# RMS normalisation of the attention branch: one mean square per query and head, spread by a copy and transposes

## The chip, the cores and the metric

The kernel runs on one core of a Trainium2 chip. Its time is the device time of one execution in microseconds (us), and the figure compared is the median over several runs. The engines of the core work side by side, each in the order of its own program, and wait for each other only through semaphores: PE (TensorE) does matmuls and transposes, DVE (VectorE) and ACT (ScalarE) work on elements, POOL (GpSimd) does the same on SBUF only, and SP issues most of the transfers. PEld is the loading of weights into PE, which runs beside its matmuls.

## The reference, cut to what matters

One layer of a decoder with three branches. Branch A is a differential attention with four heads of 64 output columns for 1024 prompt queries. Its output is normalised for each query and head, multiplied by a gain and by a gate, and put with branches B and C through `w_out`:

```python
def rms_norm(x, g):
    xf = x.astype(jnp.float32)
    y = xf * lax.rsqrt(jnp.mean(xf * xf, axis=-1, keepdims=True) + RMS_EPS)
    return (y * g.astype(jnp.float32)).astype(x.dtype)

def merge_branches(x, a_core, b_core, c_core, ga, gb, gc, lam_init, subln_g, w_out, ln_post):
    ...
    a = (rms_norm(a_core, subln_g) * (1.0 - lam_init)).reshape(n, t, W_A) * jax.nn.silu(ga)
    ...
    y = jnp.concatenate([a, b, c], axis=-1) @ w_out
    return x + rms_norm(y, ln_post)
```

The change touches only `rms_norm(a_core, subln_g)` of the 1024 prompt queries.

## The kernel before

The kernel has three stages. The first projects the input through `w_in` and works on a small sample group meanwhile. The second does the prompt attention in 64 units: eight heads (0 to 3 are branch A, 4 to 7 branch C), and for each head eight blocks q of 128 queries; unit u is head u // 8, block u % 8, and its width is 128 (q + 1) keys. The third multiplies the mixed branches by `w_out`.

The second stage is a software pipeline over u, written out by hand on each engine. In its iteration u, PE computes `scores(u + 1)`, then `attend(u - 2)` (L1857, 2 records for each of q + 1 blocks), then `turn(u - 1)` (the transposes of the probabilities, L1841, one record for each block), and after that whatever else is due in that iteration. DVE does `mask_scores(u)` (L1440) and then `probs(u - 1)` (L1456), ACT `exps(u)` (L1018), `core_evac(u - 2)` (L1039) and `pt_evac(u - 1)` (L1029). So a unit goes from PE to DVE to ACT to DVE to PE (`turn`) to ACT (`pt_evac`) to PE (`attend`).

Scores lie in two halves of PSUM that take turns. The list `ITEMS` fixes the order of everything that uses them: scores, the gates of branch B, and the items of the normalisation. Item i may be written when item i - 2 has been read (`keep_free`): a score item counts as read by `score_read` (after DVE's L1440), another one by `item_read` (ACT).

The normalisation is done twice, for the heads 0 and 1 (p = 0, tile `qa0`) and 2 and 3 (p = 1, tile `qa1`). A tile has the 128 columns of two heads on its partitions and the 1024 queries along its free dimension. `NORM_AT = {47: 0, 55: 1}` gives the iteration of its first step, s:

- s: POOL squares the tile into `TMP[0]` (L824). For p = 1 it waits for the last step of p = 0 (`nrm_done`). SP loads the gate into `TMP[2]` (L672) under the same condition.
- s + 2: PE multiplies by `bones` (1/64 within each head's 64 by 64 block, L1881): two matmuls of 512 columns. Each of the 128 rows of the result holds the mean square of its head, so that 64 rows are equal.
- s + 3: ACT takes the square root of 128 x 1024 from PSUM into `TMP[1]` (L1072).
- s + 4 to s + 7: DVE takes the reciprocal in four parts of 256 columns (L1578).
- s + 7: DVE multiplies by the gain `gsub` and the tile (L1581).
- s + 8: DVE multiplies by the gate into the tile (L1586), `nrm_done`.

After unit 63 ACT and DVE split the mixed tiles into high and low parts (`mix_high`, L1098; L1603), the first two of which are `qa0` and `qa1`, and PE starts on `w_out` (L1921 to L1923). In the iterations 51 to 54 and 56 to 59 PE also does six matmuls of the sample group's output (L1899 to L1901) at the end of its iteration, and POOL's product for branch C stands in iteration 52 (L834).

Of the kernel before, what the change touches and what calls it, by code (L numbers as in the profile page):

```python
# [20 lines left out]
P = 128  # L21
S = 1024
# [23 lines left out]
ALU = mybir.AluOpType  # L46
# [81 lines left out]
for _u in range(-1, NU):  # L128
    if _u + 1 < NU:
        ITEMS += [("s", _u + 1, c) for c in range(2 if UNITS[_u + 1][0] < HA else 1)]  # L130
    for _i in range(4):
        if _u - 2 - _i in LRU_AT:
            ITEMS += [("gate", LRU_AT[_u - 2 - _i], _i)]
    if _u - 2 in NORM_AT:
        ITEMS += [("norm", NORM_AT[_u - 2], 0)]
ITEM_NO = {it: i for i, it in enumerate(ITEMS)}
NS_BEFORE = [sum(x[0] == "s" for x in ITEMS[:i + 1]) for i in range(len(ITEMS))]
SCORE_NO = {it: NS_BEFORE[i] - 1 for it, i in ITEM_NO.items() if it[0] == "s"}
OTHER_NO = {it: i - NS_BEFORE[i] for it, i in ITEM_NO.items() if it[0] != "s"}

GROUPS = [(u, g) for u, (h, q) in enumerate(UNITS) for g in range(2 if q >= 4 else 1)]
GROUP_NO = {x: i for i, x in enumerate(GROUPS)}
# [2 lines left out]
def build(nc, a, o):  # L145

    with ExitStack() as ctx:
        def sem(name):
            return ctx.enter_context(nc.semaphore(name))
# [3 lines left out]
        def at(name, shape, dt=F32):  # L153
            size = 4
            for n in shape[1:]:
                size *= n
            size = -(-size // 32) * 32
            t = nc.alloc_sbuf_tensor_at(name, shape, dt, offset=top[0])
            top[0] += size
            return t  # L160
# [121 lines left out]
        tail = rows[0][0:3, :]  # L282
        lam2 = at("lam2", [P, 2])
        neglam = at("neglam", [P, 1])
        eps = at("eps", [P, 1])
        ss = at("ss", [P, 16])
        rstd = at("rstd", [P, 16])
# [93 lines left out]
        split_done = sem("split_done")  # L381
        scored = sem("scored")
        score_read = sem("score_read")
        item_read = sem("item_read")
        exped = sem("exped")
        pd_done = sem("pd_done")
        turned = sem("turned")
# [60 lines left out]
        def keep_free(eng, it):  # L448

            i = ITEM_NO[it]  # L450
            if i >= 2:
                b = ITEMS[i - 2]
                if b[0] == "s":
                    eng.wait_ge(score_read, SCORE_NO[b] + 1)
                else:
                    eng.wait_ge(item_read, OTHER_NO[b] + 1)

        def score_bank(it):
            return flat[:, (ITEM_NO[it] % 2) * S:(ITEM_NO[it] % 2 + 1) * S]
# [29 lines left out]
        def _(sp):  # L489
# [157 lines left out]
            for u in range(NU + 1):  # L647
                h, q = UNITS[u] if u < NU else (8, 0)
                if u == UNITS.index((HA, 2)):

                    sp.wait_ge(scored, ITEM_NO["s", UNITS.index((HA, 1)), 0] + 1)
                    sp.wait_ge(split_done, 8)
                    sp.dma_start(v_c[:], nat_out["vc"]).then_inc(vc_nat_in, 16)
                if u == min(WO_AT) - 1:
                    load_wo(0)
                    load_wo(1)
                if u - 1 in WO_AT and WO_AT[u - 1] + 2 < KT:
                    load_wo(WO_AT[u - 1] + 2)
                if u - 11 in LRU_AT:
                    f = LRU_AT[u - 11]  # L660
                    sp.wait_ge(lru_in, f + 1)
                    sp.dma_start(TMP[1][:], gate_d[GATE_AT[f"gb{f}"]]).then_inc(gate_in, 16)
                    sp.wait_ge(lru_last, f + 1)
                    sp.dma_start(lr_p[0, 0, f * P:(f + 1) * P].unsqueeze(1), w1[:, 10, f:f + 1],
                                 allow_slow_non_contiguous=True).then_inc(misc_out, 16)
                if u in NORM_AT:
                    p = NORM_AT[u]
                    if p == 0:
                        sp.wait_ge(lru_h, 4)
                    else:  # L670
                        sp.wait_ge(nrm_done, 1)
                    sp.dma_start(TMP[2][:], gate_d[GATE_AT[f"ga{p}"]]).then_inc(norm_gate_in, 16)  # L672
                if u == MIX_C_AT - 4:
                    sp.wait_ge(lru_h, 4)
                    sp.dma_start(TMP[3][:], gate_d[GATE_AT["gc0"]]).then_inc(c_gate_in[0], 16)
                if u - 4 in NORM_AT and NORM_AT[u - 4] == 1:
                    sp.wait_ge(scored, ITEM_NO["norm", 1, 0] + 1)
                    sp.dma_start(TMP[0][:], gate_d[GATE_AT["gc1"]]).then_inc(c_gate_in[1], 16)

            sp.wait_ge(mix_c, 1)  # L680
# [157 lines left out]
        def _(act):  # L838
# [225 lines left out]
            def root_steps(u):  # L1064

                if u - 8 in LRU_AT:
                    act.wait_ge(lru_om, LRU_AT[u - 8] + 1)
                    act.activation(TMP[1][:, 0:S], TMP[1][:, 0:S], ACT.Sqrt).then_inc(lru_rt, 1)
                if u - 3 in NORM_AT:
                    p = NORM_AT[u - 3]  # L1070
                    act.wait_ge(scored, ITEM_NO["norm", p, 0] + 1)
                    act.activation(TMP[1][:, 0:S], score_bank(("norm", p, 0)), ACT.Sqrt, bias=eps[:, 0:1])\  # L1072
                       .then_inc(item_read, 1)

            def sample_last(u):

# [91 lines left out]
        def _(dve):  # L1168
# [370 lines left out]
            for u in range(NU + 1):  # L1539
                if u < NU:  # L1540
                    mask_scores(u)
                if u >= 1:
                    probs(u - 1)
                if u < NU:
                    sample_events(PSTEPS + 2 * u)
                    sample_events(PSTEPS + 2 * u + 1)
                sample_last(u)
                for part in range(2):
                    if u - part in LRU_AT:
                        conv(LRU_AT[u - part], part)  # L1550
                if u - 6 in LRU_AT:
                    f = LRU_AT[u - 6]

                    dve.wait_ge(item_read, OTHER_NO["gate", f, 3] + 1)
                    dve.scalar_tensor_tensor(out=TMP[2][:, 0:S], in0=TMP[2][:, 0:S], scalar=1.0, in1=TMP[0][:, 0:S],
                                             op0=ALU.add, op1=ALU.mult).then_inc(lru_xi, 1)
                if u - 7 in LRU_AT:
                    f = LRU_AT[u - 7]

                    dve.wait_ge(lru_a, 2 * f + 2)  # L1560
                    dve.wait_ge(lru_sq, f + 1)
                    dve.scalar_tensor_tensor(out=TMP[1][:, 0:S], in0=tile_of[f"xb{f}"][:, 0:S], scalar=1.0,
                                             in1=TMP[1][:, 0:S], op0=ALU.add, op1=ALU.mult).then_inc(lru_om, 1)
                if u - 10 in LRU_AT:
                    f = LRU_AT[u - 10]
                    h = tile_of[f"xb{f}"]

                    dve.wait_ge(lru_in, f + 1)
                    dve.tensor_tensor_scan(h[:, 0:S], TMP[3][:, 0:S], TMP[2][:, 0:S], 0.0, ALU.mult, ALU.add)\
                       .then_inc(lru_h, 1)  # L1570
                    dve.wait_ge(lru_h, f + 1)
                    dve.tensor_scalar(w1[:, 10, f:f + 1], h[:, S - 1:S], 0.5, None, ALU.mult).then_inc(lru_last, 1)
                for i in range(4):
                    if u - 4 - i in NORM_AT:
                        p = NORM_AT[u - 4 - i]
                        part = TMP[1][:, i * 256:(i + 1) * 256]
                        dve.wait_ge(item_read, OTHER_NO["norm", p, 0] + 1)
                        link(dve.reciprocal(part, part))  # L1578
                if u - 7 in NORM_AT:
                    p = NORM_AT[u - 7]  # L1580
                    link(dve.scalar_tensor_tensor(out=TMP[1][:, 0:S], in0=TMP[1][:, 0:S], scalar=gsub[:, 0:1],  # L1581
                                                  in1=tile_of[f"qa{p}"][:, 0:S], op0=ALU.mult, op1=ALU.mult))
                if u - 8 in NORM_AT:
                    p = NORM_AT[u - 8]
                    dve.wait_ge(norm_gate_in, 16 * (p + 1))
                    dve.scalar_tensor_tensor(out=tile_of[f"qa{p}"][:, 0:S], in0=TMP[1][:, 0:S],  # L1586
                                             scalar=0.5 * (1.0 - LAM_INIT), in1=TMP[2][:, 0:S],
                                             op0=ALU.mult, op1=ALU.mult).then_inc(nrm_done, 1)
# [31 lines left out]
        def _(pe):  # L1620
# [240 lines left out]
            for u in range(-1, NU + 2):  # L1861
# [12 lines left out]
                        pe.matmul(score_bank(it)[:, 0:512], bdiag[:, f, w, :], TMP[0][:, k0:k0 + 512],  # L1874
                                  start=True, stop=True).then_inc(scored, 1)
                if u - 2 in NORM_AT:
                    it = ("norm", NORM_AT[u - 2], 0)
                    pe.wait_ge(sq_done, NORM_AT[u - 2] + 1)
                    keep_free(pe, it)
                    for k0 in (0, 512):  # L1880
                        ins = pe.matmul(score_bank(it)[:, k0:k0 + 512], bones[:], TMP[0][:, k0:k0 + 512],  # L1881
                                        start=True, stop=True)
                    ins.then_inc(scored, 1)
                if u == S_MS:

# [91 lines left out]
```

## Time and profile before

| | |
|---|---|
| time, median of 3 runs | 799.36 us (798.73 to 800.34) |
| profiled execution | 799.9 us, span 798.1 us |
| PE busy | 727.9 us of the span |
| DVE, ACT, POOL busy | 524.9, 334.6, 294.1 us |
| mean granted clock of TensorE | 0.927 of full speed |

The span is what the profile covers; the execution's own time is 1.8 us longer. All times in rows are counted from the start of the span. The first normalisation step of p = 0 on PE stands at 638.66 us, and PE starts on `w_out` at 700.30 us.

### The profile page before, as it was taken

The page shows a single profiled execution, that of the slowest core. Times are in us where ns is not written, and L with a number is a line of the kernel's source. Part 1 is how long each engine was busy: PE and PEld are TensorE (multiplying, and loading weights), DVE is VectorE, ACT ScalarE, POOL GpSimd, SP SyncE. Part 2 cuts the span into 40 slices and gives each one's busy share as a digit, 9 for nine tenths or more (in the row PEclk, how much of TensorE's full clock was granted, in tenths as well). Part 3 has the DMA queues.
Part 4 walks back from the last instruction along what each step waited for, and adds up shares of the span by engine and source line. Part 5 has one row for each costly group of instructions (what it writes and reads, how often), then busy time and mean ns, then how long its engine had stood idle before and what let it go on. Part 6 is the DMA issues. An engine that isn't in the chain of part 4 may idle for free.

```text
span 798.1 us, 11837 instructions
## 1 busy us (share of the span) xinstructions
PE 727.9 (91%) x4406; PEld 583.6 (73%) x4406; DVE 524.9 (66%) x845; ACT 334.6 (42%) x731; POOL 294.1 (37%) x195
## 2 busy tenths in 40 slices
PE   3699999999979999999899998897698899899996
PEld 2599998888858888888656675665466666678884
DVE  5765576555357869777688867979957594772122
ACT  7623232321412222342148746679277666651101
POOL 2343555557546546558223215402406620000000
PEclk9899999999989999999959669799687799999999
DMA  7843877968679689876832522000302603422331
GB/s 220 276 128 110 236 210 224 295 219 290 184 242 359 224 290 309 293 257 210 275 109 68 91 67 81 28 1 20 113 1 80 157 3 81 1 75 87 106 106 54
DMA packets 80244, 123.32 MB, mean 155 GB/s; under 512 B 13751, under 2 KB 57063, under 8 KB 80186
## 3 DMA queue, kind: packets, MB, share of 16 engines
q0 software_dynamic: 18432, 67.12, 25.5%
q1 hardware_dynamic: 61754, 55.43, 24.1%
q8 instruction: 36, 0.59, 0.3%
q14 instruction: 22, 0.18, 0.1%
HBM read 109.79 MB, written 12.77 MB: 154 GB/s over the span
## 4 chain that ended last, share of the span: by engine, by line
PE 73%; DVE 11%; DMA 6%; ACT 5%; issue 4%; POOL 1%; SPq 0%; ACTq 0%; DVEq 0%
PE ps L1796 11%; PE ps L1797 10%; PE ps L1798 10%; PE ps L1857 8%; PE ps L1841 4%; PE ps L1771 4%; PE ps L1921 4%; PE ps L1922 4%; PE ps L1923 4%; PE ps L1824 3%; PE ps L1826 3%; PE ps L1825 2%; DMA qrep_c<-q_d 2%; PE ps L1874 2%; DVE T L1440 2%
## 5 line engine op out<-in xcount | busy, mean ns | idle before, releaser
L1796 PE MATMUL ps<-xh,wh 128*128 128x344 f32 x576 | 195.2, 339 | 1.5 <-DVE xl L1189 1.5
L1797 PE MATMUL ps<-xl,wh 128*128 128x344 f32 x576 | 185.3, 322 | 0.0
L1798 PE MATMUL ps<-xh,wl 128*128 128x344 f32 x576 | 185.1, 321 | 0.0
L1796 PEld LDWEIGHTS ps<-xh,wh 128*128 128x128 f32 x576 | 109.4, 190 | 22.5 <-issue 21.8
L1797 PEld LDWEIGHTS ps<-xl,wh 128*128 128x128 f32 x576 | 109.7, 190 | 0.0
L1798 PEld LDWEIGHTS ps<-xh,wl 128*128 128x128 f32 x576 | 109.4, 190 | 0.0
L732 POOL DMA_INDIRECT kbuf<-in_cache_a_k,index x64 | 80.6, 1259 | 76.9 <-DVE sc L1248 60.3
L740 POOL DMA_INDIRECT vbuf<-in_cache_a_v,index x64 | 66.5, 1038 | 97.8 <-PE ps L1771 84.9
L1246 DVE TENSOR_TENSOR prod<-kbuf,qrep 128x1024 f32<-128x1024 f32 x64 | 80.6, 1260 | 25.7 <-DMA kbuf<-in_cache_a_k,index 22.8
L725 POOL TENSOR_TENSOR wl<-wraw,wh 128x1024 fp32r<-128x1024 f32 x24 | 64.0, 2665 | 85.6 <-ACT wh L850 85.6
L1018 ACT ACTIVATE E<-T,negmax 128x128 f32<-128x128 f32 (+7 forms) x96 | 73.6, 769 | 22.6 <-DVE negmax L1440 22.4
L1248 DVE TENSOR_REDUCE sc<-prod 128x32 f32<-128x1024 f32 x64 | 78.1, 1220 | 2.2
L1824 PE MATMUL ps<-KH,QH 32*128 32x512 f32 (+6 forms) x144 | 58.8, 461 | 13.4 <-DVE negmax L1440 10.7
L1440 DVE CUSTOM_DVE_ANT_0 T<-ps,mask_a 128x128 f32<-128x128 f32 (+7 forms) x64 | 46.1, 754 | 27.3 <-ACT E L1018 17.5
L1841 PE MATMUL ps<-ident,E 128*128 128x128 f32 x288 | 52.3, 315 | 11.4 <-DVE E L1456 9.1
L1824 PEld LDWEIGHTS ps<-KH,QH 32*128 32x128 f32 (+1 forms) x144 | 27.6, 214 | 43.5 <-issue 22.9
L1841 PEld LDWEIGHTS ps<-ident,E 128*128 128x128 f32 x288 | 35.1, 156 | 25.5 <-DVE E L1456 10.9
L1029 ACT ACTIVATE PT<-ps 128x512 f32<-128x512 f32 (+2 forms) x96 | 43.6, 488 | 22.0 <-PE ps L1841 21.2
L1921 PE MATMUL ps<-wo,mh 128*128 128x512 f32 x128 | 50.7, 396 | 1.7 <-issue 1.4
L1826 PE MATMUL ps<-KH,QL 32*128 32x512 f32 (+6 forms) x144 | 52.2, 395 | 0.0
L1825 PE MATMUL ps<-KL,QH 32*128 32x512 f32 (+6 forms) x144 | 50.8, 393 | 0.0
L1922 PE MATMUL ps<-wo,mh 128*128 128x512 f32 x128 | 50.5, 395 | 0.0
(261 smaller groups left out, 1241.3 us busy)
## 6 DMA issues: line engine op xcount, KB each, us to landing
wraw<-in_w_in SPq DMA_DIRECT2D x24, 512.0 KB, 7.5
gate_d<-passing SPq DMA_DIRECT2D x8, 516.0 KB, 4.4
TMP<-gate_d SPq DMA_DIRECT2D x8, 516.0 KB, 4.2
xraw<-in_x_prompt SPq DMA_DIRECT2D x8, 512.0 KB, 4.1
out<-nat SPq DMA_DIRECT2D x8, 512.0 KB, 6.0
kc<-in_w_out SPq DMA_DIRECT2D x8, 512.0 KB, 3.5
x_res<-in_x_prompt SPq DMA_DIRECT2D x8, 512.0 KB, 4.1
out<-y_sb SPq DMA_DIRECT2D x8, 512.0 KB, 2.8
```

The lines of the kernel that those rows point to most:

```text
L732: pool.indirect_dma_start(kbuf[n % 3][:].rearrange("p s d -> p (s d)"), None, ck, bass.IndirectOffsetOnAxis(ap=index[:, b:b + 1], axis=0), ...
L1018: act.activation(E[e][:, 0:w], T[k % 2][:, 0:w], ACT.Exp, bias=negmax[:, k % 4:k % 4 + 1], scale=-1.0, accum_out=den[:, u % 4, c:c + 1]).t ...
L1246: link(dve.tensor_tensor(prod[:], kbuf[n % 3][:], qrep[b % 2][:].unsqueeze(1).to_broadcast([P, CH, W_BR]), ALU.mult))
L1248: dve.tensor_reduce(sc[b % 2][:, CH * c:CH * (c + 1), :], prod[:].rearrange("p s (h d) -> p s h d", d=DKA), AX, ALU.add).then_inc(k_used, 1)
L1796: pe.matmul(pr, wh[t % 2][:, k, :], xh[:, k, cols], start=(k == 0), stop=False)
L1797: pe.matmul(pr, wh[t % 2][:, k, :], xl[:, k, cols], start=False, stop=False)
L1798: ins = pe.matmul(pr, wl[t % 2][:, k, :], xh[:, k, cols], start=False, stop=(k == KT - 1))
L1824: pe.matmul(out[:, ck_], qh[r, cq], kh[r, ck_], start=True, stop=False)
L1826: ins = pe.matmul(out[:, ck_], ql[r, cq], kh[r, ck_], start=False, stop=True)
L1841: ins = pe.transpose(ps[:, 4 + i % 2, k * P:(k + 1) * P], E[2 * u % 4][:, c:c + P], ident[:])
L1921: pe.matmul(out, mh[:, k, cols], wo[k][:, 0, w_], start=(k == 0), stop=False)
L1922: pe.matmul(out, mh[:, k, cols], wo[k][:, 1, w_], start=False, stop=False)
```

## The change

The mean square is formed once for each query and head instead of in 64 equal rows. At s + 2 PE takes the squares as weights, in eight blocks of 128 queries, and two columns of `bones` as the moving operand: eight matmuls that leave 128 queries x 16 in PSUM (item `ms`). ACT takes the square root of these 16 columns into a new tile `rs` at s + 3. At s + 4 DVE takes its reciprocal and copies each value over 64 columns of `TMP[1]` (`rs_done`). At s + 5 PE turns `TMP[1]` back with eight 128 x 128 transposes into a new item `norm` of the score halves. At s + 6 DVE multiplies the tile, the gain and this item, from PSUM, into `TMP[1]` (`norm_read`), and at s + 7 it multiplies by the gate. `keep_free` waits for `norm_read` where the item two before is `norm`. A new item in the list changes which half the scores behind it use.

```diff
@@ -132,11 +132,14 @@
         if _u - 2 - _i in LRU_AT:
             ITEMS += [("gate", LRU_AT[_u - 2 - _i], _i)]
     if _u - 2 in NORM_AT:
-        ITEMS += [("norm", NORM_AT[_u - 2], 0)]
+        ITEMS += [("ms", NORM_AT[_u - 2], 0)]
+    if _u - 5 in NORM_AT:
+        ITEMS += [("norm", NORM_AT[_u - 5], 0)]
 ITEM_NO = {it: i for i, it in enumerate(ITEMS)}
 NS_BEFORE = [sum(x[0] == "s" for x in ITEMS[:i + 1]) for i in range(len(ITEMS))]
 SCORE_NO = {it: NS_BEFORE[i] - 1 for it, i in ITEM_NO.items() if it[0] == "s"}
-OTHER_NO = {it: i - NS_BEFORE[i] for it, i in ITEM_NO.items() if it[0] != "s"}
+OTHERS = [it for it in ITEMS if it[0] in ("gate", "ms")]
+OTHER_NO = {it: i for i, it in enumerate(OTHERS)}
 
 GROUPS = [(u, g) for u, (h, q) in enumerate(UNITS) for g in range(2 if q >= 4 else 1)]
 GROUP_NO = {x: i for i, x in enumerate(GROUPS)}
@@ -282,6 +285,7 @@
         tail = rows[0][0:3, :]
         lam2 = at("lam2", [P, 2])
         neglam = at("neglam", [P, 1])
+        rs = at("rs", [P, 2 * NQ])
         eps = at("eps", [P, 1])
         ss = at("ss", [P, 16])
         rstd = at("rstd", [P, 16])
@@ -381,7 +385,7 @@
         split_done = sem("split_done")
         scored = sem("scored")
         score_read = sem("score_read")
-        item_read = sem("item_read")
+        item_read, norm_read, rs_done = sem("item_read"), sem("norm_read"), sem("rs_done")
         exped = sem("exped")
         pd_done = sem("pd_done")
         turned = sem("turned")
@@ -452,6 +456,8 @@
                 b = ITEMS[i - 2]
                 if b[0] == "s":
                     eng.wait_ge(score_read, SCORE_NO[b] + 1)
+                elif b[0] == "norm":
+                    eng.wait_ge(norm_read, b[1] + 1)
                 else:
                     eng.wait_ge(item_read, OTHER_NO[b] + 1)
 
@@ -674,7 +680,7 @@
                     sp.wait_ge(lru_h, 4)
                     sp.dma_start(TMP[3][:], gate_d[GATE_AT["gc0"]]).then_inc(c_gate_in[0], 16)
                 if u - 4 in NORM_AT and NORM_AT[u - 4] == 1:
-                    sp.wait_ge(scored, ITEM_NO["norm", 1, 0] + 1)
+                    sp.wait_ge(scored, ITEM_NO["ms", 1, 0] + 1)
                     sp.dma_start(TMP[0][:], gate_d[GATE_AT["gc1"]]).then_inc(c_gate_in[1], 16)
 
             sp.wait_ge(mix_c, 1)
@@ -1067,10 +1073,9 @@
                     act.wait_ge(lru_om, LRU_AT[u - 8] + 1)
                     act.activation(TMP[1][:, 0:S], TMP[1][:, 0:S], ACT.Sqrt).then_inc(lru_rt, 1)
                 if u - 3 in NORM_AT:
-                    p = NORM_AT[u - 3]
-                    act.wait_ge(scored, ITEM_NO["norm", p, 0] + 1)
-                    act.activation(TMP[1][:, 0:S], score_bank(("norm", p, 0)), ACT.Sqrt, bias=eps[:, 0:1])\
-                       .then_inc(item_read, 1)
+                    it = ("ms", NORM_AT[u - 3], 0)
+                    act.wait_ge(scored, ITEM_NO[it] + 1)
+                    act.activation(rs[:], score_bank(it)[:, 0:2 * NQ], ACT.Sqrt, bias=eps[:, 0:1]).then_inc(item_read, 1)
 
             def sample_last(u):
 
@@ -1570,19 +1575,21 @@
                        .then_inc(lru_h, 1)
                     dve.wait_ge(lru_h, f + 1)
                     dve.tensor_scalar(w1[:, 10, f:f + 1], h[:, S - 1:S], 0.5, None, ALU.mult).then_inc(lru_last, 1)
-                for i in range(4):
-                    if u - 4 - i in NORM_AT:
-                        p = NORM_AT[u - 4 - i]
-                        part = TMP[1][:, i * 256:(i + 1) * 256]
-                        dve.wait_ge(item_read, OTHER_NO["norm", p, 0] + 1)
-                        link(dve.reciprocal(part, part))
+                if u - 4 in NORM_AT:
+                    dve.wait_ge(item_read, OTHER_NO["ms", NORM_AT[u - 4], 0] + 1)
+                    link(dve.reciprocal(rs[:], rs[:]))
+                    dve.tensor_copy(TMP[1][:, 0:S].rearrange("p (n d) -> p n d", d=64),
+                                    rs[:].unsqueeze(2).to_broadcast([P, 2 * NQ, 64])).then_inc(rs_done, 1)
+                if u - 6 in NORM_AT:
+                    p = NORM_AT[u - 6]
+                    it = ("norm", p, 0)
+                    dve.wait_ge(scored, ITEM_NO[it] + 1)
+                    dve.scalar_tensor_tensor(out=TMP[1][:, 0:S], in0=tile_of[f"qa{p}"][:, 0:S], scalar=gsub[:, 0:1],
+                                             in1=score_bank(it), op0=ALU.mult, op1=ALU.mult).then_inc(norm_read, 1)
                 if u - 7 in NORM_AT:
                     p = NORM_AT[u - 7]
-                    link(dve.scalar_tensor_tensor(out=TMP[1][:, 0:S], in0=TMP[1][:, 0:S], scalar=gsub[:, 0:1],
-                                                  in1=tile_of[f"qa{p}"][:, 0:S], op0=ALU.mult, op1=ALU.mult))
-                if u - 8 in NORM_AT:
-                    p = NORM_AT[u - 8]
                     dve.wait_ge(norm_gate_in, 16 * (p + 1))
+                    dve.wait_ge(norm_read, p + 1)
                     dve.scalar_tensor_tensor(out=tile_of[f"qa{p}"][:, 0:S], in0=TMP[1][:, 0:S],
                                              scalar=0.5 * (1.0 - LAM_INIT), in1=TMP[2][:, 0:S],
                                              op0=ALU.mult, op1=ALU.mult).then_inc(nrm_done, 1)
@@ -1874,12 +1881,19 @@
                         pe.matmul(score_bank(it)[:, 0:512], bdiag[:, f, w, :], TMP[0][:, k0:k0 + 512],
                                   start=True, stop=True).then_inc(scored, 1)
                 if u - 2 in NORM_AT:
-                    it = ("norm", NORM_AT[u - 2], 0)
+                    it = ("ms", NORM_AT[u - 2], 0)
                     pe.wait_ge(sq_done, NORM_AT[u - 2] + 1)
                     keep_free(pe, it)
-                    for k0 in (0, 512):
-                        ins = pe.matmul(score_bank(it)[:, k0:k0 + 512], bones[:], TMP[0][:, k0:k0 + 512],
+                    for q in range(NQ):
+                        ins = pe.matmul(score_bank(it)[:, 2 * q:2 * q + 2], TMP[0][:, q * P:(q + 1) * P], bones[:, 0:P:64],
                                         start=True, stop=True)
+                    ins.then_inc(scored, 1)
+                if u - 5 in NORM_AT:
+                    it = ("norm", NORM_AT[u - 5], 0)
+                    pe.wait_ge(rs_done, NORM_AT[u - 5] + 1)
+                    keep_free(pe, it)
+                    for q in range(NQ):
+                        ins = pe.transpose(score_bank(it)[:, q * P:(q + 1) * P], TMP[1][:, q * P:(q + 1) * P], ident[:])
                     ins.then_inc(scored, 1)
                 if u == S_MS:
 
```

## Rows read from the trace of the kernel before

**Rows 1.** The page, granted TensorE clock in 40 slices of the span, in tenths.

```profile
PEclk9899999999989999999959669799687799999999
```

**Rows 2.** Windows of the second stage's end: busy us of each engine (instructions), granted clock.

```profile
core 0: us, PE busy (x) PEld busy (x) DVE busy (x) ACT busy (x) POOL busy (x), PEclk, DMA share, GB/s
642.46:662.23 19.77, 19.77 (x115) 13.18 (x116) 18.69 (x27) 10.29 (x24) 2.54 (x2) 1.00 0.08 24
663.29:689.46 26.17, 26.15 (x147) 17.01 (x147) 15.52 (x29) 15.26 (x35) 0.00 (x0) 1.00 0.56 41
689.46:700.30 10.84, 7.22 (x57) 6.13 (x58) 5.39 (x10) 7.72 (x15) 0.00 (x0) 1.00 0.01 2
```

**Rows 3.** Waits of PE from 638.4 to 700.4: total us, times, longest.

```profile
PE ps L1857 <- ACT PT L1029: 2.5, 4, 0.8
PE ps L1921 <- issue: 1.4, 1, 1.4
PE ps L1824 <- ACT TMP L1072: 0.5, 1, 0.5
```

**Rows 4.** Chain that ended last, from 638 to 700.4: start us, length us, what.

```profile
638.66 1.72 PE ps L1881 x4
...
641.29 1.12 ACT TMP L1072
...
642.46 0.49 PE ps L1824
...
665.03 1.02 PE ps L1841 x8
...
681.30 0.80 PE ps L1857 x6
682.10 0.59 PE ps L1841 x4
...
684.11 1.02 PE ps L1857 x8
```

**Rows 5.** The same chain, from 297.5 to 301 in the first stage.

```profile
297.73 0.55 PE ps L1771 x8
298.28 1.88 PE ps L1678 x16
```

**Rows 6.** Line L1678: ns shortest/median/longest, starts, shapes.

```profile
L1678 PE MATMUL ps<-w,bdiag x16: 256/256/277, 298.2 to 299.9; 128*128 128x8 f32 x16
```

**Rows 7.** The same chain, from 560 to 600.

```profile
581.47 1.58 PE ps L1874 x2
...
585.07 0.28 ACT w L1083
585.38 0.26 DVE w L1507
...
591.00 0.86 PE ps L1874 x2
```

**Rows 8.** Groups by line and shape, 638 to 700: busy us, mean ns | idle before.

```profile
L1578 DVE RECIPROCAL TMP<-TMP 128x256 f32<-128x256 f32 x8 | 14.0, 1746 | 0.0
L1881 PE MATMUL ps<-TMP,bones 128*128 128x512 f32 x8 | 3.8, 593 | 0.0
L1581 DVE SCALAR_TENSOR_TENSOR TMP<-TMP,gsub,qa 128x1024 f32<-128x1024 f32 x2 | 2.6, 1285 | 0.1
...
L1440 DVE CUSTOM_DVE_ANT_0 T<-ps,mask_c 128x768 f32<-128x768 f32 x2 | 1.9, 958 | 0.6 <-DVE TMP L1578 0.6
```

**Rows 9.** Order of time, 688 to 700.5: start, length, engine [idle before <-releaser].

```profile
690.88 1.15 ACT L1018 ACTIVATE E<-T,negmax 128x1024 f32<-128x1024 f32 x1 [0.74 <-DVE negmax L1440]
...
692.44 0.98 ACT L1029 ACTIVATE PT<-ps 128x512 f32<-128x512 f32 x2
...
693.48 1.74 PE L1857 MATMUL ps<-PT,v_c 128*64 128x128 f32 x14 [0.80 <-ACT PT L1029]
```

## The prediction

> **What bounds the kernel now.** I read the granted clock first: in the stretch that the change touches, from 638 us on, it is at its full level of 2.4 GHz [rows 1, 2]; the low slices lie before it. Then the windows of this stretch: PE is busy 19.77 of 19.77 us and 26.15 of 26.17 us in the two long pieces, whatever DVE does beside it, which is nearly full in the first (18.69 us) and little over half full in the second (15.52 of 26.17 us) [rows 2]. The reader is to see that PE has no gap there into which work could be put, and that a busy DVE is not the same as a DVE that is waited for. Third, the waits of PE up to the start of `w_out`: 2.5 us for ACT's `pt_evac`, 1.4 us at the change of stage, and a single wait of 0.5 us that the normalisation causes, for its square root [rows 3]. None names DVE. So until 689 us the program runs at the pace of PE's own list of instructions, and after that at a relay from PE's transposes to ACT and back to PE.
>
> The chain gives what one instruction adds to that list. Its pieces follow each other without overlap, and the lengths of single records do not: the 512-column matmuls of L1881 last 593 ns each by their mean [rows 8], but four of them take 1.72 us of the chain, 0.43 us each [rows 4]. All PE costs below are steps of the chain.
>
> **The change, part by part.**
>
> *Mean squares on PE.* Out go two matmuls of 512 columns (four records, fp32 needs two each): 1.72 us for each p [rows 4]. In come eight with 128 x 128 weights and 2 moving columns, sixteen records. The nearest row is L1678: also eight fp32 matmuls with 128 x 128 weights, 8 moving columns, sixteen records in 1.88 us [rows 5], or 0.1175 us a record. I take that, since with 8 columns or 2 it is the weights that pace it: +0.16 us for each p. The bounds: below, the shorter weights of L1771 go at 0.55 / 8 = 0.069 us a record [rows 5], which makes 1.10 us (-0.62); above, sixteen L1678 records that do not overlap at all, at 256 ns [rows 6], make 4.10 us (+2.38).
>
> The eight matmuls of 8 columns step at 0.235 us each, far above what so few columns need [rows 5]. The Trainium skill (TensorE: Matmul & The Clock Gate, section Back-to-back issue gap) says that a matmul of 1 to 64 columns costs about 60 cycles, the 25 ns issue floor; by that the sixteen records would take 0.4 us and the sum below would fall by 3 us to -1.2 us. The row contradicts it here, where each record has weights of its own.
>
> *Transposes on PE.* New are eight fp32 transposes of 128 x 128 for each p. `turn` has that very form: eight of them take 1.02 us [rows 4]. Nothing has to be bounded: the same shape, the same operands' kinds, in the same stage. They stand behind `turn(u - 1)`, another row of transposes, so no change of form is paid. Twice 1.02 us: +2.04 us.
>
> *Square root on ACT.* 128 x 1024 from PSUM (1.12 us [rows 4]) becomes 128 x 16; the sample group's square root of that shape takes 0.28 us [rows 7]. The load of the table before it stays. For p = 0 PE stood waiting for this, 0.45 us in front of the scores at 642.46 [rows 3, 4]: the square root now ends 0.84 us sooner, PE comes 0.16 us later, and the wait is gone: -0.45 us. For p = 1 PE had sample matmuls to do and did not wait [rows 3]: nothing.
>
> *DVE.* Out go eight reciprocals of 256 columns, 14.0 us, and the product L1581, 2.6 us [rows 8]. In come twice a reciprocal of 16 columns (0.26 us [rows 7]), a copy over 1024 columns and a product from PSUM; both I take at L1581's 1.285 us [rows 8], and a cheaper copy would only add slack. DVE is relieved of about 11 us. As no wait of PE names it [rows 3], this is worth nothing until the end of the stage. There, `exps(63)` waited 0.74 us for a mask that the reciprocal and the product of u = 62 had held back, and with it the evacuation at 692.44 [rows 9]. The relay of the last units with and without that delay differs by under 0.1 us, because the evacuation also needs PE's transposes, which are not ready sooner. I take -0.1 us; below, 0, above, the 0.74 us.
>
> *New waits.* Take p = 1, and count from S, the end of `scores(61)`, 681.30 [rows 4]. PE does `attend` and `turn` (0.80 + 0.59), then the transposes until S + 2.4, and `scores(62)` until S + 3.8 (1.42 us, 682.69 to 684.11). These scores now need the mask of unit 61 read, as the new item shifts the turns by one: DVE masks it in 0.96 us [rows 8], at S + 1.1, 1.3 us in time. The product waits for the transposes, so DVE stands idle until S + 2.5 and ends it at S + 3.8. Behind it on DVE stands only the mask of unit 62, whose scores arrive at that moment. `scores(63)` needs the item free at S + 5.5: 1.7 us in time. If that cover were gone, the product's 1.285 us would come onto the path. For p = 0 the sample matmuls on PE give over a microsecond more. `rs_done` is posted an iteration ahead of its use. The gate product comes one iteration earlier, and with it POOL's second square and SP's second load; nothing of POOL's or SP's is waited for there.
>
> *Sum.* 2 x 0.16 + 2 x 1.02 - 0.45 - 0.1 = +1.8 us. The profiled execution took 799.9 us (span 798.1 and 1.8 around it), so its like would take 801.7; it lies 0.5 us above the median of the runs. On the median of 799.36: 801.2 us, 0.23% slower. That is barely over the 0.2%, 1.6 us, that a measurement of this kernel can tell.
>
> **The rivals.**
>
> *DVE paced the end (faster).* The stage from 638.4 on holds 4.4 us of waits on PE [rows 3]. If DVE's lateness stood behind all of them, by way of ACT, relief would give back 4.4 us against 2.36 us of added PE work: -2.0 us, 797.3 us. It is faster only if more than 3.96 us of the 4.4 come back. Against it: the waits name `pt_evac`, which follows PE's transposes directly, and 1.4 us is the change of stage. Chance 0.05.
>
> *The short matmuls are cheap (no change).* If two columns go faster than eight and a record costs 0.069 us, as with L1771 [rows 5], the sum is +0.25 us: 799.6 us. Against it: L1678 has the same weights. Chance 0.10. The issue floor of the Trainium skill (TensorE: Matmul & The Clock Gate, section Back-to-back issue gap) would carry this rival on to 798.2 us; L1678's 0.1175 us speaks against that.
>
> *The end gives some back (no change).* If all of the 0.74 us that `exps(63)` waited [rows 9] returns, the sum is +1.2 us: 800.5 us. For it: DVE is what it names. Chance 0.10.
>
> *A new wait (slower).* The product on DVE or the tighter turns of the score halves hold PE, at the price of the product, 1.3 us for one p or for both: 802.5 to 803.8 us. Against it: the 1.3 and 1.7 us of slack. Chance 0.08.
>
> *The clock falls (slower).* Two columns a matmul and eight transposes in a row give the array little to do. At a granted clock of about half, two records of L1874 took 1.58 us, at the full one 0.86 us [rows 7], 1.84 times as much. If one unit of 2.81 us (681.30 to 684.11 [rows 4]) for each p ran so, it would cost 2.4 us each: 805.9 us. Against it: the clock stays at 1.00 through windows full of `turn`'s transposes [rows 2]. The Trainium skill (TensorE: Matmul & The Clock Gate, section Part 4: PE-mode transpose) says that transposes do not count as a busy PE; it speaks for this rival. Chance 0.05.
>
> **How the numbers follow.** The forecast, +1.2 to +2.6 us by its bounds near the nearest rows, has 0.62; about two thirds of it lie above 1.6 us. Slower by over 0.2%: 0.44 of the forecast with 0.08 and 0.05, so 0.57. Within 0.2%: 0.18 of the forecast with 0.10 and 0.10, so 0.38. Faster: 0.05. The range from 799.4 to 803.4 us holds the forecast, both cases of no change and most of the new wait; the runs' own spread of 0.8 us either way is inside it. The full bound of records without overlap (+6.3 us) and the low clock stay outside.
>
> **What would show it.** After the change the chain should have a piece of sixteen mean-square records of about 1.9 us and one of eight transposes of about 1.0 us, for each p; the wait of 0.45 us for the square root gone; the clock at 1.00; PE's start on `w_out` 1.8 us later than 700.30, and DVE some 11 us less busy. Wrong would be a short-matmul piece under 1.2 us, a wait of PE on `norm_read` or on a mask, or waits of the last three units that shrink by more than 0.5 us.

## The result

The changed kernel takes 805.94 us in the median of 20 runs, the kernel before 799.62 us in the median of 20: a ratio of 1.0076, 95% interval 1.0054 to 1.0097. It is slower by 6.3 us, where 801.2 us and a range up to 803.4 us were forecast. Measured again beside the experiments it took 803.47 us against 800.18 us, 1.0046 (1.0021 to 1.0071). Executions over 1.5% above the fastest of their kernel (two of these 20, and one of the kernel before beside the last two experiments) are slow runs and are left out of the intervals and of the last two columns of the table below. The profiled execution took 805.45 us, with a span of 803.5 us.

The page of the changed kernel, busy times and the granted clock in 40 slices, against [rows 1]:

```profile
PE 729.7 (91%) x4446; PEld 587.2 (73%) x4446; DVE 512.7 (64%) x841; ACT 333.1 (41%) x731; POOL 294.9 (37%) x195
...
PEclk9799999999989999999879578999695879999998
```

DVE is less busy by 12.2 us, PE busier by 1.8 us. New is a 7 in the slice from 643 to 663 us, where all was 9 before. Windows of the same execution show what it is (columns as in [rows 2]); the stretch from 636.98 us is the short mean-square matmuls of p = 0, that from 675.00 us those of p = 1:

```profile
626.00:631.00 5.00, 4.36 (x34) 3.67 (x34) 2.82 (x7) 3.88 (x8) 3.42 (x2) 1.00 0.41 79
631.00:636.98 5.98, 4.69 (x38) 3.86 (x36) 2.54 (x4) 3.83 (x8) 3.59 (x2) 1.00 0.74 270
636.98:638.66 1.68, 1.68 (x17) 1.66 (x16) 1.09 (x2) 1.63 (x7) 1.57 (x1) 1.00 0.04 15
639.00:652.00 13.00, 13.00 (x41) 7.97 (x40) 6.49 (x15) 5.86 (x12) 2.83 (x2) 0.50 0.00 0
653.00:675.00 22.00, 21.80 (x140) 15.10 (x138) 9.22 (x22) 9.48 (x25) 1.89 (x1) 1.00 0.08 26
675.00:676.68 1.68, 1.68 (x17) 1.63 (x17) 0.00 (x0) 1.66 (x5) 0.00 (x0) 1.00 0.00 0
676.68:705.00 28.32, 25.48 (x160) 18.03 (x158) 12.75 (x27) 16.76 (x36) 0.00 (x0) 1.00 0.65 38
```

Directly behind the short matmuls of p = 0 the clock is at 1.2 GHz for some 13.5 us, and PE is busy all that time, but its work takes nearly twice as long (1.84 times by `attend`, below). Behind those of p = 1 nothing happens. The kernel before, in the same part of the program (its mean square is the stretch from 638.66 us):

```profile
633.00:638.66 5.66, 4.45 (x34) 3.62 (x33) 2.53 (x4) 4.22 (x9) 3.63 (x3) 1.00 0.75 271
638.66:640.38 1.72, 1.72 (x6) 0.48 (x4) 1.52 (x2) 1.65 (x7) 1.72 (x1) 1.00 0.04 17
640.38:650.18 9.80, 9.35 (x50) 5.57 (x49) 9.19 (x16) 7.62 (x15) 2.73 (x2) 1.00 0.00 0
```

In front of the mean square PE waits much the same in both, 1.2 to 1.3 of 6 us. What differs on PE up to the fall is the mean square itself: four records of 512 columns before, sixteen of two columns after. The chain of the changed kernel has the pieces that were forecast, against [rows 4]:

```profile
636.98 1.68 PE ps L1888 x16
638.66 0.42 PE ps L1831
...
649.94 1.47 PE ps L1864 x6
...
652.46 1.01 PE ps L1896 x8
...
654.86 0.42 PE ps L1831
...
675.00 1.68 PE ps L1888 x16
...
685.98 0.80 PE ps L1864 x6
...
687.37 0.87 PE ps L1896 x8
```

The short matmuls cost 1.68 us, the transposes 1.01 us (they begin at the low clock) and 0.87 us; nothing waits for the square root. The six records of `attend` (L1864) take 1.47 us in the low stretch and 0.80 us outside. From `scores(51)` to `scores(54)` it is 16.2 us (638.66 to 654.86), against 9.8 us before (640.38 to 650.18 in the windows above): +6.4 us, of which +0.6 us is work on PE's list (transposes less the wait). The rest of the way to `w_out` costs +0.8 us, the transposes of p = 1. The two executions also differ by 1.7 us in front of the change, in favour of the changed one, which is why their spans differ by 5.4 us only.

### The profile page after: what moved, and what is told of

Read it like the earlier page. It is cut to its first block, busy times and chain, and to the rows that moved or that the text cites. A ratio compares the mean times of both kernels' runs of the same rounds, so it can differ in the third digit from the quotient of the medians.

```text
span 803.5 us, 11917 instructions
## 1 busy us (share of the span) xinstructions
PE 729.7 (91%) x4446; PEld 587.2 (73%) x4446; DVE 512.7 (64%) x841; ACT 333.1 (41%) x731; POOL 294.9 (37%) x195
## 4 chain that ended last, share of the span: by engine, by line
PE 73%; DVE 12%; DMA 5%; ACT 4%; issue 4%; SPq 1%; POOL 0%; ACTq 0%; DVEq 0%
PE ps L1803 11%; PE ps L1804 10%; PE ps L1805 10%; PE ps L1864 7%; PE ps L1848 4%; PE ps L1778 4%; PE ps L1935 4%; PE ps L1936 4%; PE ps L1937 4%; PE ps L1831 3%; PE ps L1833 2%; PE ps L1832 2%; DMA qrep_c<-q_d 2%; DVE T L1445 2%; PE ps L1881 2%
```

## The experiments

A kernel's time varies by several us from run to run, and so does the mean clock that each run lists. The last column of this table is the time at the low level that the mean clock c and the span give, 2 (1 - c) x span, as a mean over the runs; single runs of one kernel scatter about it with a standard deviation of 5 to 8 us. About half of a difference in it is PE time lost, where PE sets the pace. Percentages are those of the ratio in the table, which differs a little from that of the two medians.

| kernel | median us | ratio to before (95%) | runs | low clock, us |
|---|---|---|---|---|
| before, beside the first four | 800.18 | | 29 | 114.7 |
| before, beside the next three | 799.92 | | 23 | 116.9 |
| before, beside the last two | 798.57 | | 22 | 112.4 |
| changed, first time | 805.94 | 1.0076 (1.0054 to 1.0097) | 18 | 124.4 |
| changed, again | 803.47 | 1.0046 (1.0021 to 1.0071) | 11 | 122.3 |
| short matmuls 128 columns wide | 801.28 | 1.0007 (0.9985 to 1.0030) | 12 | 112.8 |
| short matmuls alone | 803.43 | 1.0051 (1.0031 to 1.0072) | 7 | 127.8 |
| transposes alone | 801.27 | 1.0027 (1.0006 to 1.0049) | 12 | 115.1 |
| short matmuls twice | 811.97 | 1.0154 (1.0113 to 1.0196) | 6 | 127.9 |
| DVE and ACT relieved alone | 800.62 | 1.0014 (0.9992 to 1.0035) | 12 | 117.8 |
| fillers, kernel before | 799.53 | 0.9988 (0.9970 to 1.0006) | 12 | 97.8 |
| fillers moved, kernel before | 799.40 | 1.0024 (0.9997 to 1.0051) | 12 | 93.9 |
| fillers moved, changed kernel | 805.27 | 1.0078 (1.0050 to 1.0105) | 12 | 99.7 |

Ends of low stretches below are read from windows of 0.5 us.

**The changed kernel again.**

> The changed kernel once more, beside the others. Theory C (clock): the sixteen short records of the mean squares, two moving columns each, leave PE so little to do that TensorE's granted clock falls to 0.5 behind them, mostly for the first normalisation (p = 0), for some 10 to 14 us; this costs about 6 us of the 6.3 us between the medians. It expects +4 to +8 us on the kernel before and a stretch at 0.5 between 637 and 655 us. Theory T (transposes and the tighter turns of the score halves cost it): the same time, but PE late at the transposes (652 to 653 us) and at waits on masks. Theory P (phase): the fall is a matter of where the earlier stretches happen to lie; some looks at the changed kernel show no fall and a time like before.

+0.46%, or 3.3 us between the medians, a little under what was expected. Its windows show two stretches at 0.5, and the second lies behind the short matmuls:

```profile
635.50:638.50 3.00, 3.00 (x16) 2.95 (x14) 2.43 (x5) 1.32 (x3) 2.36 (x2) 0.50 0.17 69
639.00:641.50 2.50, 2.50 (x20) 2.10 (x18) 0.00 (x0) 2.45 (x6) 2.35 (x1) 1.00 0.00 0
642.00:648.50 6.50, 6.50 (x21) 3.85 (x21) 3.07 (x10) 4.32 (x9) 0.00 (x0) 0.50 0.00 0
649.00:705.00 56.00, 52.22 (x334) 37.60 (x334) 24.49 (x54) 29.62 (x66) 1.89 (x1) 1.00 0.44 30
```

So a first, short stretch can come from the waits in front of the normalisation alone; it is seen in several kernels below. The second one was as expected, at 10 us of low clock in all. Theory P, by which the fall comes and goes, is not borne out: between 631 and 660 us all five traces with the short matmuls, here and below, have 10 to 20 us of low clock (by the mean clock of that window), and the six without them 0 to 3.5 us.

**The same matmuls, wide.**

```diff
-ins = pe.matmul(score_bank(it)[:, 2 * q:2 * q + 2], TMP[0][:, q * P:(q + 1) * P], bones[:, 0:P:64],
+ins = pe.matmul(score_bank(it)[:, q * P:(q + 1) * P], TMP[0][:, q * P:(q + 1) * P], bones[:],
...
-act.activation(rs[:], score_bank(it)[:, 0:2 * NQ], ACT.Sqrt, bias=eps[:, 0:1])
+act.activation(rs[:], score_bank(it)[:, 0:S:64], ACT.Sqrt, bias=eps[:, 0:1])
```

> The changed kernel with the eight mean-square matmuls 128 columns wide (all of bones as the moving operand, the square root reads every 64th column): the same weights, number of instructions, order and waits. Theory C: the array has 64 times the columns to work on at the same pace of records (about 1.7 to 2.1 us for the sixteen), so the clock stays at 1.00 from 637 to 700 us and the time is +0.5 to +2 us on the kernel before, some 5 us below the changed kernel. Theory T and theory P: no difference to the changed kernel, +4 to +8 us.

+0.07%. The sixteen records took 2.09 us for p = 0 (partly at the low clock) and 1.79 us for p = 1 in the chain. Its windows:

```profile
637.00:640.00 3.00, 3.00 (x15) 2.67 (x14) 1.51 (x4) 2.18 (x6) 1.79 (x1) 0.50 0.24 98
640.50:705.00 64.50, 60.72 (x379) 43.35 (x378) 30.15 (x67) 37.32 (x80) 4.32 (x3) 1.00 0.34 26
```

The short stretch of the waits is there, and then none: the wide matmuls began in it, at 639.60 us, and behind them the clock stayed up. That it would be at 1.00 from 637 us on was a miss by this stretch. With the same instructions, weights and waits, 128 columns in place of two take away what the change cost beyond its work, within the interval. The changed kernel beside it took 2.2 us more between the medians, where some 5 us were expected; its trace has the same short stretch in front, and fell again. Over the runs the low clock is 10.8 us shorter than in the changed kernel (112.8 against 123.6, the mean over its 29 runs), and no longer than before.

**The short matmuls alone**, in the kernel before.

```diff
-for k0 in (0, 512):
-    ins = pe.matmul(score_bank(it)[:, k0:k0 + 512], bones[:], TMP[0][:, k0:k0 + 512],
+for q in range(NQ):
+    ins = pe.matmul(score_bank(it)[:, 2 * q:2 * q + 2], TMP[0][:, q * P:(q + 1) * P], bones[:, 0:P:64],
...
-act.activation(TMP[1][:, 0:S], score_bank(("norm", p, 0)), ACT.Sqrt, ...)
+act.activation(TMP[1][:, 0:S].rearrange("p (n d) -> p n d", d=64),
+               score_bank(("norm", p, 0))[:, 0:16].unsqueeze(2).to_broadcast([P, 16, 64]), ACT.Sqrt, ...)
```

> The kernel before with only the short mean-square matmuls in place of the two wide ones; the square root reads these 16 columns spread over 1024, so the values of branch A are not the reference's, and all else (reciprocals, products) is as before. Theory C: the clock falls behind the short matmuls as in the changed kernel, +4 to +7 us. Theory T: within 0.5 us of the kernel before. Theory P: as the kernel before or a little over.

+0.51%, at the lower end of what was expected, with the two stretches of the changed kernel, though PE's own list is the same to 0.1 us (1.68 for 1.72 us, twice):

```profile
639.50:642.00 2.50, 2.50 (x20) 2.28 (x20) 0.00 (x0) 2.45 (x6) 2.17 (x1) 1.00 0.00 0
643.00:649.00 6.00, 6.00 (x20) 3.69 (x19) 5.22 (x10) 4.28 (x10) 0.00 (x0) 0.50 0.00 0
```

The sixteen records ran at full clock here, from 639.70 to 641.38 us in the chain, and the fall came right behind them.

**The transposes alone**, in the kernel before, of a constant tile.

```diff
+if _u - 5 in NORM_AT:
+    ITEMS += [("tr", NORM_AT[_u - 5], 0)]
...
+if u - 5 in NORM_AT:
+    it = ("tr", NORM_AT[u - 5], 0)
...
+    keep_free(pe, it)
+    for q in range(NQ):
+        ins = pe.transpose(score_bank(it)[:, q * P:(q + 1) * P], mask_c[:, q * P:(q + 1) * P], ident[:])
+    ins.then_inc(scored, 1)
```

> The kernel before with the eight transposes added at the place where the change has them, of a constant tile into a score half that nobody reads, so that the turns of the halves shift as in the change. Theory C: +2.0 us for 16 transposes of 0.128 us and no fall of the clock from 637 to 700 us. Theory T: +4 to +7 us. Theory P: +2 us.

+0.27% (0.06 to 0.49%), 1.1 us between the medians, for two pieces of 0.87 us; beside the short stretch of the waits (637.5 to 641.0 us) none. The low clock over the runs is that of before. Theory T falls: the transposes and the turns of the score halves cost their work, and within the interval nothing that comes near +4 us.

**The short matmuls twice.**

```diff
-for q in range(NQ):
+for q in list(range(NQ)) * 2:
     ins = pe.matmul(score_bank(it)[:, 2 * q:2 * q + 2], ...
```

> The changed kernel with its eight short mean-square matmuls issued twice (16 matmuls, 32 records, 3.4 us for each p instead of 1.7). Theory C, short matmuls let the clock fall: more than the 3.4 us of PE work; behind the first normalisation (p = 0) a stretch at 0.5 of 10 us or more in any case, and probably one behind p = 1 (about 675 to 690 us), which the changed kernel does not show: +8 to +14 us on the kernel before, +5 to +9 on the changed one. A rival in which the fall has nothing to do with the short matmuls: +3.4 us on the changed kernel, no new stretch.

+1.54%, 12 us on before, 6.0 and 8.5 us on the changed kernel's two medians. The stretch at 0.5 reaches from 633 to 654 us. It begins in the waits, over 5 us in front of the short matmuls, and ends some 8 us behind them; the 32 records of p = 0 took 6.62 us in it. Those of p = 1, between 679.22 and 682.69 us, left the clock alone, against what I held probable:

```profile
633.50:653.50 20.00, 18.96 (x73) 15.25 (x74) 7.64 (x15) 9.43 (x20) 6.32 (x3) 0.50 0.04 18
654.50:679.22 24.72, 24.52 (x159) 17.39 (x157) 10.80 (x26) 10.26 (x26) 1.89 (x1) 1.00 0.07 23
679.22:682.69 3.47, 3.47 (x34) 3.42 (x33) 0.00 (x0) 2.19 (x5) 0.00 (x0) 1.00 0.00 0
682.69:705.00 22.31, 20.82 (x123) 14.03 (x122) 12.16 (x26) 12.43 (x28) 0.00 (x0) 1.00 0.87 49
```

So short matmuls are not enough: behind 24.5 busy us of 24.7 even 3.5 us of them do nothing.

**DVE and ACT relieved alone**, in the kernel before: square root over 16 columns, each reciprocal over 4.

```diff
-act.activation(TMP[1][:, 0:S], score_bank(("norm", p, 0)), ACT.Sqrt, ...)
+act.activation(TMP[1][:, 0:16], score_bank(("norm", p, 0))[:, 0:16], ACT.Sqrt, ...)
...
-part = TMP[1][:, i * 256:(i + 1) * 256]
+part = TMP[1][:, i * 4:(i + 1) * 4]
```

> The kernel before with the square root over 16 columns and each reciprocal over 4 instead of 256, so the rest of the 1024 scale values is stale and branch A's values are not the reference's; PE's work is that of the kernel before. It takes away 14 us of DVE and 1.7 us of ACT. My step: worth -0.5 us (PE's wait for the square root), within 0.2% of the kernel before, since no wait of PE names DVE. Rival, DVE paced the end: -2 to -4 us, with the waits of PE on ACT from 689 us on shrinking by more than 0.5 us.

+0.14%, no difference. The waits of PE on ACT at the end, from 686 to 704 us, are 2.2 us where the kernel before has 2.3 us. The 14 us of reciprocals were worth nothing, and the rival by which DVE paced the end falls.

**Fillers in PE's waits**, in the kernel before.

```diff
+HOLD = {43: 5, 44: 4, 45: 4, 46: 2, 47: 1, 48: 1, 49: 2}
...
+if u in HOLD:
...
+    for _ in range(HOLD[u]):
+        pe.matmul(ps[:, VB, 0:256], ident[:], mask_c[:, 0:256], start=True, stop=True)
 if u >= 2:
     attend(u - 2)
```

> The kernel before with idle PE time filled: in iterations 43 to 49 one to five extra matmuls of 256 columns (0.43 us each at full clock) in front of attend, into a bank that nobody reads then, where PE waits for ACT and DVE and the clock lies at 0.5 from 606 to 627 us. Theory C, the clock follows what PE does: the stretch at 0.5 goes or shrinks to under 10 us, and none follows at 635 to 641 us. As ACT and DVE are nearly full from 604 to 620 us, this gives back less than the 10 us that PE loses there: -5 to 0 us on the kernel before. Rival, the stretches are tied to the place in the program: they stay, and the fillers cost +2 to +8 us.

The low stretch from 606 to 627 us shrank to one from 621.5 to 629.0 us, and none followed (nor did one in the kernel before); the clock does follow what PE does. The time did not: -0.12% (-0.30% to +0.06%). The chain of this run has 4.3 us of the fillers themselves in it, in four pieces from 625.40 us on, so a part of what the clock gave went to them.

**The fillers moved**, first in the kernel before, then in the changed one: `HOLD, HOLD_T = {43: 5, 44: 4, 45: 4, 49: 2}, {45: 4}`, the latter between `attend` and `turn`.

> The kernel before with the fillers of the run before this one moved to where PE still waited: four of them between attend and turn in iteration 45 (a wait of 2.0 us for DVE), none in iterations 46 to 48, where they lay on the path at 0.6 to 2.0 us. Theory C: no stretch at 0.5 from 604 to 700 us, or one of 3.4 us; -4 to -1 us on the kernel before, and so below both kernels. Rival, the fillers only move the stretches: one of 6.8 us or more stays, and the time is within 1 us of the kernel before.

> The changed kernel with the same fillers, among them two just before the short mean-square matmuls. Theory C, that the fall needs PE's waits before the short matmuls as well as these: no or a short (3.4 us) stretch at 0.5 behind the first normalisation, and +1 to +2 us on the run with these fillers in the kernel before, which is the PE work that the change adds. Rival, the short matmuls suffice by themselves: a stretch of 6.8 us or more behind them, +4 us or more on that run.

In the kernel before only a stretch from 634.5 to 638.5 us is left, and still nothing is gained, +0.24% (-0.03% to +0.51%), against the -4 to -1 us expected. In its chain the transfer of `w_out` (`kc<-in_w_out`) stands with 9.11 us from 622.84 us: ACT waits for it in its own order, and the faster PE only waits longer for ACT, 3.9 us in one piece in front of the short stretch. In the changed kernel, the wait there is 3.1 us, and behind it:

```profile
606.00:635.50 29.50, 24.78 (x148) 18.92 (x146) 18.19 (x26) 19.21 (x38) 23.57 (x9) 1.00 0.53 154
637.00:649.00 12.00, 12.00 (x42) 8.56 (x42) 4.61 (x11) 7.02 (x15) 3.37 (x2) 0.50 0.00 0
650.50:700.00 49.50, 47.67 (x301) 33.67 (x300) 22.96 (x52) 24.90 (x58) 1.90 (x1) 1.00 0.42 33
```

A stretch of 14 us against one of 4 us with the same fillers, and 5.9 us between the medians. Taken by what was written down beforehand, this is the rival's outcome: 6.8 us or more, +4 us or more. But the fillers did not take the wait away, they put it together in one place, and the clock fell behind it at 636 us, before the short matmuls began at 637.51 us; so this run doesn't show what the short matmuls do without a wait in front. The second normalisation shows that, in every trace.

## Why the prediction was wrong

**The clock.** The step that failed is the rival "the clock falls", in its chance and in its evidence. It was given a chance of 0.05 because the clock stood at 1.00 "through windows full of `turn`'s transposes". Those windows are of stretches in which PE is full, and of transposes, whose moving side is 128 columns. Neither fits sixteen records of two columns behind a stretch in which PE had just waited 1.3 of 6 us. The page had the warning: the low slices in front of 638 us [rows 1] lie where PE waits, and the windows that I read began behind them [rows 2]. Nor could the nearest row, L1678, give it. Its sixteen records of eight columns left the clock alone in the kernel before, but they stood behind a full PE (columns as in [rows 2]):

```profile
286.00:298.28 12.28, 12.28 (x92) 9.62 (x90) 11.18 (x17) 2.92 (x7) 6.82 (x4) 1.00 0.79 277
298.28:300.16 1.88, 1.88 (x17) 1.88 (x18) 1.81 (x6) 0.00 (x0) 1.23 (x2) 1.00 0.17 61
300.16:312.00 11.84, 11.42 (x78) 10.07 (x77) 10.04 (x21) 4.44 (x13) 6.45 (x5) 1.00 0.89 296
```

The row was good for the price of the records and said nothing of what they do behind a wait. The rival's price was wrong as well: one unit of 2.81 us for each p was assumed, and 6.5 to 13.5 us behind p = 0 alone were seen in the two traces of the changed kernel. That its 805.9 us is what was measured is chance. The Trainium skill's rule that speaks for this rival (TensorE: Matmul & The Clock Gate, section Part 4: PE-mode transpose) names the transposes as what does not count as a busy PE; no run here bears that out, since sixteen more of them left the low clock at 115.1 us against 114.7 us.

**PE's list of work.** It was forecast at +1.8 us. The mean squares were taken at 1.88 us by L1678 and took 1.68 us, the transposes at 1.02 us and took 1.01 and 0.87 us (0.87 us for both p in the second trace; that `turn`'s own eight stand behind matmuls of another form, these behind transposes, may be why they are shorter, and no run tested it), the wait of 0.45 us went, and the end gave nearly nothing. That makes -0.08 + 1.88 - 0.45 = +1.35 us. With half of the added low clock (123.6 less 115.6 us, half is 4.0 us) it makes +5.4 us; the mean over the 29 runs of the changed kernel lies 4.8 us above that over the first 52 of the kernel before (804.9 against 800.2 us). The mechanism was right, and the sizes of the four terms to 0.2 us a piece; what was missing is larger than all of them together.

**DVE, ACT and the new waits.** As forecast: DVE's relief is worth nothing (the run with the relief alone), no wait of PE names `norm_read`, `rs_done` or a mask. These are all its waits in the changed kernel from 636 to 705 us (total us, times, longest):

```profile
PE ps L1864 <- ACT PT L1035: 2.4, 4, 0.7
```

The copy took 0.694 us where 1.285 us was taken, which gives only slack.

**The rival of cheap short matmuls** falls: 0.105 us a record, not 0.069 us. The Trainium skill gives the time of a weight load as its columns over 1.2 GHz (TensorE: Matmul & The Clock Gate, section LDWEIGHTS (loading the stationary operand)), an estimate of 107 ns for 128; the trace agrees at the full clock, with 105 ns a record (at the low one the 32 records of the doubled form took 207 ns each). The issue floor of 25 ns that the prediction took from the Trainium skill (TensorE: Matmul & The Clock Gate, section Back-to-back issue gap) is given there for a matmul by itself, with nothing for its weight load, and does not hold here, where every record has weights of its own.

**What stays open.** That the fall needs the waits as well as the short matmuls is shown from one side: with wide matmuls behind the same waits no second stretch came, and behind a full PE (p = 1) even twice the short matmuls did nothing. That it is the waits, and not something else in which p = 0 and p = 1 differ, is argued. Short matmuls of p = 0 with all waits in front removed were not tried, because the transfer of `w_out` holds ACT there. How often the short stretch of the waits comes by itself in the kernel before is not known from these traces; its own has none. Nor was a version found that beats both kernels: the wide form is within 0.3% of the kernel before and still does the transposes for nothing.

## What to carry to other kernels

A matmul with few moving columns and new weights cost as much here as its weight load, and it cost again: where PE had just waited, a row of them was followed by a fall of the clock, and what stood behind ran at little over half its pace. If the weights have to be loaded anyway, moving 128 columns cost nearly nothing more (0.11 us for sixteen records) and kept the clock. A row of the profile gives the price of a form where it stands; what PE did before it belongs to the comparison too. Work taken from an engine that nobody waits for was worth nothing, and is no payment for work added to the one that sets the pace.

## What the hardware showed that was not expected

Sixteen fp32 records with 128 x 128 weights took 1.68 us with two moving columns and 1.79 us with 128. Where the granted clock was full during the former (three traces, p = 0), it fell 0.3 to 1.3 us behind their end, for 6.5 to 13.5 us, although PE was busy without a gap during the whole stretch; where it had already fallen in front of them (two traces), it stayed low for some 8 to 9 us behind them. Keeping the clock up for some 20 us elsewhere (97.8 and 93.9 us of low clock instead of 116.9 and 112.4 us) did not shorten the program at all: the chain of the one run holds fillers, that of the other the transfer of `w_out`.
